# Seven block products in place of eight for the gate and up weights of 82 chunks

**Trace summary.** One profiled execution on the slowest core, in us unless ns is written; L12 is line 12 of the kernel. 1 busy time (PEld: TensorE's weight loads), 2 busy tenths in 40 slices (PEclk: granted clock), 3 DMA queues, 4 the chain that ended last, 5 costly groups with the idle time before them and its releaser, 6 DMA issues.

```text
span 2918.3 us, 47475 instructions; the slowest of 8 cores (2916.4 to 2918.3 us)
## 1 busy us (share of the span) xinstructions
PE 2879.5 (99%) x14660; PEld 1302.1 (45%) x14660; DVE 1425.0 (49%) x2311; ACT 1173.7 (40%) x1846; POOL 500.9 (17%) x479
## 2 busy tenths in 40 slices
PE   6999999999999999999999999999999999999998
PEld 2444454444444444444445444444444444444443
DVE  3445535453444455554453546555445355545346
ACT  3122365744656552321136664321114667431113
POOL 0012100332131321310010032320010123220001
PEclk9999999999999999999999999999999999999999
DMA  8973532263465537222222112522222221133222
GB/s 197 226 169 109 124 101 66 72 139 108 109 145 124 115 99 220 87 80 80 80 73 77 62 59 72 202 74 79 80 80 73 73 66 59 66 96 125 77 80 94
DMA packets 83326, 300.37 MB, mean 103 GB/s; under 512 B 9744, under 2 KB 9744, under 8 KB 82832
## 3 DMA queue, kind: packets, MB, share of 16 engines
q1 hardware_dynamic: 61216, 218.16, 22.5%
q0 software_dynamic: 21872, 79.18, 14.0%
HBM read 282.62 MB, written 68.68 MB: 120 GB/s over the span
## 4 chain that ended last, share of the span: by engine, by line
PE 92%; ACT 4%; issue 2%; DVE 1%; DMA 1%; POOL 0%; ACTq 0%; SPq 0%; DVEq 0%; POOLq 0%
PE ps L700 42%; PE ps L716 21%; PE ps L832 7%; PE ps L855 4%; PE ps L840 3%; PE ps L871 3%; PE ps L748 3%; PE ps L774 2%; PE ps L760 2%; PE ps L794 2%; ACT sb_hrs L1045 1%; ACT sb_hrs L1042 1%; PE ps L876 1%; PE ps L805 1%; DMA sb_ring<-w 0%
## 5 line engine op out<-in xcount | busy, mean ns | idle before, releaser
L700 PE MATMUL ps<-sb_xn,sb_ring 128*128 128x512 bf16 x5632 | 1251.1, 380 | 13.0 <-DMA sb_ring<-w 8.0
L700 PEld LDWEIGHTS ps<-sb_xn,sb_ring 128*128 128x128 bf16 x5632 | 540.1, 98 | 679.5 <-issue 51.3
L716 PE MATMUL ps<-sb_act,sb_ring 128*128 128x512 bf16 x2816 | 626.8, 379 | 0.0
L967 ACT ACTIVATE sb_th<-ps 128x512 f32<-128x512 f32 x224 | 133.7, 597 | 758.2 <-PE ps L700 758.2
L716 PEld LDWEIGHTS ps<-sb_act,sb_ring 128*128 128x128 bf16 x2816 | 269.8, 98 | 328.6 <-issue 10.9
L1194 DVE SCALAR_TENSOR_TENSOR sb_h<-ps,sb_h 128x512 f32<-128x512 f32 x384 | 265.0, 691 | 284.5 <-PE ps L716 283.8
L1150 DVE SCALAR_TENSOR_TENSOR sb_wg<-sb_th,ps 128x512 bf16<-128x512 f32 x224 | 154.1, 688 | 394.8 <-ACT sb_th L967 394.8
L553 POOL TENSOR_TENSOR sb_rstd<-sb_rstd,sb_P 128x512 f32<-128x512 f32 x144 | 188.3, 1318 | 682.8 <-ACT sb_P L926 682.8
L1066 ACT ACTIVATE sb_P<-ps 128x1024 bf16<-128x1024 f32 (+1 forms) x208 | 207.2, 996 | 216.1 <-PE ps L774 212.4
L832 PE MATMUL ps<-sb_xn,sb_ring 128*128 128x512 bf16 x1024 | 231.4, 379 | 0.0
L748 PE MATMUL ps<-sb_xn,sb_ring 128*128 128x512 bf16 x832 | 195.9, 379 | 0.0
(11 more groups left out here) (81 smaller groups left out, 2383.7 us busy)
## 6 DMA issues: line engine op xcount, KB each, us to landing
sb_ring<-wb SPq DMA_DIRECT2D x297, 512.0 KB, 3.3
sb_ring<-w POOLq DMA_DIRECT2D x99, 512.0 KB, 7.0
wb<-sb_ring SPq DMA_DIRECT2D x99, 512.0 KB, 5.1
out<-sb_h POOLq DMA_DIRECT2D x24, 512.0 KB, 3.3
sb_h<-x SPq DMA_DIRECT2D x16, 512.0 KB, 12.1
sb_h<-x POOLq DMA_DIRECT2D x16, 512.0 KB, 7.1
out<-sb_h POOLq DMA_DIRECT2D x16, 256.0 KB, 2.3
sb_ring<-p POOLq DMA_DIRECT2D x4, 512.0 KB, 5.6
```

Source lines behind the costliest of these rows:

```text
L700: mm = pe.matmul(b, lhsT=r[:, e, k, :], rhs=xn[n % 2][:, k, slab(s)], start=(k == 0), stop=(k == 7))
L716: mm = pe.matmul(b, lhsT=r[:, m % 2, c, :], rhs=act_b[:, 2 * c + s, :], start=(c == 0), stop=(c == nch - 1))
L967: act.activation(out=take_th(i % 2, s_wg, i + 1), in_=ps[2 * (i % 2)], func=AF.Tanh, scale=0.5).then_inc(s_th, 1)
```

**Old kernel.**

- median of 3 runs: 2919.27 us (2918.51 to 2919.41)
- the profiled execution: span of its slowest core, core 1: 2918.3 us (all cores: 2916.4 to 2918.3)
- TensorE matmul, weight load: busy 2879.5 us (99%), 1302.1 us (45%)
- VectorE, ScalarE, GpSimd: busy 1425.0 us (49%), 1173.7 us (40%), 500.9 us (17%)
- gate and up products (L700), 5632 matmuls: 42% of the chain that ended last
- down products (L716), 2816 matmuls: 21% of that chain
- cached weight units: 297 loads of 512 KB, 3.3 us from issue to landing
- data moved: 300.37 MB, mean 103 GB/s; 197 and 226 GB/s in the first two of 40 slices
- granted TensorE clock: 0.998 on every core

**Computes.**

```python
D_MODEL, D_FF = 1024, 2816
def swiglu_ffn(x, w_gu, w_down):
    g, u = jnp.split(x @ w_gu, 2, axis=-1)
    return (jax.nn.silu(g) * u) @ w_down

h = h + 0.5 * swiglu_ffn(rms_norm(h, ffn1_norm[i]), ffn1_w_gu[i], ffn1_w_down[i])
u = rms_norm(h, mix_norm[i])                  # shared by both attentions and the gates
# qkv = u @ w_in; chunked attention A (8 heads) and B (8 query heads, 2 kv heads), QK-norm
h = h + (sig(u @ w_gate_a) * (ya @ w_proj_a) + sig(u @ w_gate_b) * (yb @ w_proj_b)) @ w_out
h = h + 0.5 * swiglu_ffn(rms_norm(h, ffn2_norm[i]), ffn2_w_gu[i], ffn2_w_down[i])
h = h + sigmoid(rms_norm(h, ple_norm[i]) @ w_ple_gate[i]) * (p[i] @ w_ple_proj[i])
```

**Patch.** In the thirds of the list `WINO`, gate and up of a chunk are taken as one product of a 2x2 block matrix of weights (gate, up by the two halves of the 1024 inputs) and a 2x2 block matrix of activations (the two halves by the two slabs), in Winograd's form: seven block products of 4 matmuls, not eight. It needs four differences of activations for each block (`make_T`, into the attention's Q buffer) and four sums or differences of weights for each chunk (`make_sums`), which VectorE makes in the thirds `MAKES`; they are written back as units of their own, "s", and loaded again through the same ring. Partial results stay in PSUM and are read out between the products that are added on top. Silu is ScalarE's own function in these thirds. The down products begin with the first six or seven chunks of four outputs, before the last chunk is added.

```diff
+WINO = tuple((n, 0, T) for n in (2, 3) for T in range(3)) + ((1, 1, 0), (2, 1, 0)) + tuple(
+    (NPASS - 1, 1, T) for T in range(3))
+MAKES = tuple((1, 0, T) for T in range(3)) + tuple((0, 1, T) for T in range(3))
+P1, P2, P6, P7, P5, P4, P3 = range(7)
...
+def wino_order(T):
+    def when(g, p):
+        if g == 1:
+            return (3, 3.5, 7, 9, 13, 15, 19)[p]
+        return 7 * g + 2 * p
+    return sorted(((g, p) for g in range(nch_of(T)) for p in range(7)), key=lambda x: when(*x))
...
+def wino_banks(n, w, T, g):
+    base, j = 3 * wino_set(n, w, T, g), g // 2
+    return base + (j + 1) % 3, base + (j + 2) % 3, base + j % 3
+def down_banks(n, w, T):
+    if (n, w, T) not in WINO:
+        return (0, 1, 2, 3)
+    own = wino_set(n, w, T, nch_of(T) - 1)
+    other = 3 * (1 - own)
+    return other, other + 1, other + 2, wino_banks(n, w, T, nch_of(T) - 1)[1]
...
-        stream.extend((n, "gu", w, c) for c in range(c0, c1))
+        for c in range(*THIRDS[T]):
+            stream.append((n, "gu", w, c))
+            if (n, w, T) in WINO or (n, w, T) in MAKES:
+                stream.append((n, "s", w, c))
         stream.extend((n, "dn", w, T, mp) for mp in range(4))
...
+    T_all = Q[:, :, :].rearrange("p a b -> p (a b)").rearrange("p (j k t) -> p j k t", j=4, k=4)
+    c1, c2, c3 = tt, [hrs[i][:, :] for i in range(2)], [th[i][:, :] for i in range(2)]
...
+    def wait_slot(eng, V):
+        if FIRST[V]:
+            eng.wait_ge(s_wb[SLOT[V]], kept_until(V) * 16)
+        if source_of_made(V) is not None:
+            eng.wait_ge(s_made, made_until(source_of_made(V)) * 4)
+        if not made(V):
+            eng.wait_ge(*freed(V))
...
+            banks = down_banks(n, w, T)
+            ahead = 4 if (n, w, T) in WINO else 0
+            for d, (m, s) in enumerate(down_order(n, w, T)[:ahead]):
+                r = unit(n, "dn", w, T, m // 2)[:, 0:2 * nch * 128].rearrange(
+                    "p (a c n) -> p a c n", a=2, c=nch)
+                b = take(banks[d], s_hd, hd_at(n, w, T, m, s))
+                for c in range(nch - 1):
+                    if m == 0:
+                        pe.wait_ge(s_act, group_at(n, w, c0 + c, s))
+                    pe.matmul(b, lhsT=r[:, m % 2, c, :], rhs=act_b[:, 2 * c + s, :],
+                              start=(c == 0), stop=False, skip_group_check=True)
             for d, (m, s) in enumerate(down_order(n, w, T)):
...
+        def wino(n, w, T):
+            c0, first = THIRDS[T][0], wino_groups_before(n, w, T)
+            x, t = xn[n % 2], WINO_FFNS.index((n, w)) * 4
+            for g, p in wino_order(T):
+                i = first + g
+                raw = unit(n, "gu", w, c0 + g)[:, :].rearrange("p (a k n) -> p a k n", a=2, k=8)
+                own = unit(n, "s", w, c0 + g)[:, :].rearrange("p (a k n) -> p a k n", a=4, k=4)
+                kb, ka, kd = wino_banks(n, w, T, g)
+                fresh = T == 0 and g < 2
+                if p == P1:
+                    b = take(kb, s_l1, i + 1)
+                    for k in range(4):
+                        if fresh:
+                            pe.wait_ge(s_xn, norm_at(n, 2 * w, 0) * 8 + k + 1)
+                        mm = pe.matmul(b, lhsT=raw[:, 0, k, :], rhs=x[:, k, slab(0)], start=(k == 0),
+                                       stop=False, skip_group_check=True)
+                if p == P2:
+                    b = take(ka, s_g0, i + 1)
+                    for k in range(4):
+                        if fresh:
+                            pe.wait_ge(s_xn, norm_at(n, 2 * w, 0) * 8 + k + 5)
+                        mm = pe.matmul(b, lhsT=raw[:, 0, 4 + k, :], rhs=x[:, 4 + k, slab(0)],
+                                       start=(k == 0), stop=(k == 3))
+                if p == P6:
+                    pe.wait_ge(s_c1, i + 1)
+                    if fresh:
+                        pe.wait_ge(s_T, t + 2)
+                    for k in range(4):
+                        mm = pe.matmul(ps[kb], lhsT=own[:, 0, k, :], rhs=T_all[:, 1, k, :], start=False,
+                                       stop=False, skip_group_check=True)
+                if p == P7:
+                    b = take(kd, s_u0, i + 1)
+                    if fresh:
+                        pe.wait_ge(s_T, t + 3)
+                    for k in range(4):
+                        mm = pe.matmul(b, lhsT=own[:, 1, k, :], rhs=T_all[:, 2, k, :], start=(k == 0),
+                                       stop=False, skip_group_check=True)
+                if p == P5:
+                    pe.wait_ge(s_c2, i + 1)
+                    for k in range(4):
+                        mm = pe.matmul(ps[kb], lhsT=own[:, 2, k, :], rhs=T_all[:, 0, k, :], start=False,
+                                       stop=False, skip_group_check=True)
+                if p == P4:
+                    pe.wait_ge(s_c3, i + 1)
+                    if fresh:
+                        pe.wait_ge(s_T, t + 4)
+                    for k in range(4):
+                        mm = pe.matmul(ps[kd], lhsT=raw[:, 1, 4 + k, :], rhs=T_all[:, 3, k, :], start=False,
+                                       stop=(k == 3), skip_group_check=True)
+                if p == P3:
+                    pe.wait_ge(s_u1, i + 1)
+                    for k in range(4):
+                        mm = pe.matmul(ps[kb], lhsT=own[:, 3, k, :], rhs=x[:, 4 + k, slab(1)], start=False,
+                                       stop=(k == 3), skip_group_check=True)
+                mm.then_inc(s_wp, 1)
...
+        def wino(n, w, T, job):
...
+                act.wait_ge(s_y, n * 16)
+            for g, p in wino_order(T):
+                i, s = first + g, g % 2
+                before = acts + max(2 * g - 4, 0)
+                if p == P1:
+                    act.wait_ge(s_act, before + (g > 1))
+                    act.wait_ge(s_wp, product_at(n, w, T, g, P1))
+                    act.activation(out=c1[s], in_=ps[wino_banks(n, w, T, g)[0]],
+                                   func=AF.Copy).then_inc(s_c1, 1)
+                if p == P6:
+                    act.wait_ge(s_g0, i + 1)
+                    act.activation(out=c1[s], in_=c1[s], func=AF.Silu).then_inc(s_l0, 1)
+                    act.wait_ge(s_wp, product_at(n, w, T, g, P6))
+                    act.activation(out=c2[s], in_=ps[wino_banks(n, w, T, g)[0]],
+                                   func=AF.Copy).then_inc(s_c2, 1)
+                if p == P7:
+                    out = take_th(s, s_act, acts + 2 * g + 2)
+                    act.wait_ge(s_wp, product_at(n, w, T, g, P7))
+                    act.activation(out=out, in_=ps[wino_banks(n, w, T, g)[2]],
+                                   func=AF.Copy).then_inc(s_c3, 1)
+                if p == P3:
+                    act.wait_ge(s_act, before + 2 * (g > 1))
+                    act.wait_ge(s_wp, product_at(n, w, T, g, P3))
+                    act.activation(out=wg[s][:, :], in_=ps[wino_banks(n, w, T, g)[0]],
+                                   func=AF.Silu).then_inc(s_l1, 1)
...
+        def make_T(n, w, j):
+            x, t = xn[n % 2], WINO_FFNS.index((n, w)) * 4
+            B11, B12, B21, B22 = (x[:, 4 * k:4 * k + 4, slab(s)] for k in range(2) for s in range(2))
+            if j == 0:
+                dve.wait_ge(s_xn, norm_at(n, 2 * w, 1) * 8 + 8)
+                if w == 1 and n < NPASS - 1:
+                    dve.wait_ge(s_wp, product_at(n + 1, 0, 2, nch_of(2) - 1, P3))
+                else:
+                    dve.wait_ge(s_m3, (n + w) * 64)
+                dve.tensor_tensor(out=T_all[:, 0], in0=B12, in1=B11, op=ALU.subtract).then_inc(s_T, 1)
+            if j == 1:
+                dve.wait_ge(s_T, t + 1)
+                dve.tensor_tensor(out=T_all[:, 1], in0=B22, in1=T_all[:, 0],
+                                  op=ALU.subtract).then_inc(s_T, 1)
+            if j == 2:
+                dve.tensor_tensor(out=T_all[:, 2], in0=B22, in1=B12, op=ALU.subtract).then_inc(s_T, 1)
+            if j == 3:
+                dve.wait_ge(s_T, t + 2)
+                dve.tensor_tensor(out=T_all[:, 3], in0=B21, in1=T_all[:, 1],
+                                  op=ALU.subtract).then_inc(s_T, 1)
...
+        def make_sums(n, w, c, half):
+            R, U = PLACE[(n, "gu", w, c)], PLACE[(n, "s", w, c)]
+            m = (made_until(U) - 1) * 4
+            raw = ring[SLOT[R]][:, :].rearrange("p (a k) -> p a k", a=4)
+            own = ring[SLOT[U]][:, :].rearrange("p (a k) -> p a k", a=4)
+            if half == 0:
+                dve.wait_ge((s_wc if from_cache(R) else s_w)[SLOT[R]], loads_until(R) * 16)
+                wait_slot(dve, PRIOR[U])
+                dve.tensor_tensor(out=own[:, 2], in0=raw[:, 2], in1=raw[:, 3], op=ALU.add
+                                  ).then_inc(s_made, 1)
+                dve.tensor_tensor(out=own[:, 1], in0=raw[:, 0], in1=raw[:, 2], op=ALU.subtract
+                                  ).then_inc(s_made, 1)
+            else:
+                dve.wait_ge(s_made, m + 1)
```

(193 more changed lines are left out.)

13 lines of the change are left out of this document (7 added, 6 removed).

**Predicted.** The prediction took TensorE, busy for 99% of the span, to bound the kernel. It summed 2919.3 - 70.8 + 15 + 5 + 4 = 2872.5 us and predicted 2872 us, range 2856 to 2895 us.

**Effect.** Change in run time: -1.5%.

The kernel with the change takes 2876.77 us in the median, 42.5 us less than before. The ratio to the kernel before is 0.9848, with a 95% interval of 0.9812 to 0.9883: faster by about 1.5%. The forecast was 2872 us, in a range of 2856 to 2895 us. The profiled execution has a span of 2875.6 us on its slowest core, core 4, against 2918.3 us; the eight cores now lie between 2870.0 and 2875.6 us.

The account below looks back on a forecast made before the run.

Parts of the forecast that it names:

- the main term: In 82 chunks of the feed-forward thirds, 32 matmuls become 28: 328 fewer on TensorE, 70.8 us saved.
- "0.216 us each", all on the path: Gate and up matmuls in the plain thirds take 0.216 us each without a gap, so all 70.8 us shorten the kernel.
- No wait in the steady part: Inside changed thirds, a read-out under 1 us fits within the 2.6 us of three products, so TensorE never waits.
- Loads of 174 GB/s should hold: In changed thirds, weight loads rise to 1 MB per 6.04 us, 174 GB/s; expected to hold with less slack.
- 5 us for each of three starts, 15 us: At three block starts, VectorE's lag, four difference passes of 1.2 us and ScalarE's table load cost 5 us each.
- The table load in the same chain: At the three block starts, ScalarE's table load of 1.28 us comes in the chain with the activation differences.
- 0.5 us for the last chunk of each third, 5 us: In each of 11 thirds the last chunk has no partner, so its read-out shows: 0.5 us each, 5 us.
- 4 us for the weight sums beside attention: VectorE's weight sums beside attention, 44 chunks of about 1.7 us each, mostly hide; 4 us lost.
- the list of edges: Losses expected outside the steady part: block starts 15 us, last chunks of thirds 5 us, weight sums 4 us.
- The rival, each chunk's loads 1.2 us late: Two ring slots per chunk halve lookahead; 82 late chunks lose 98 us, about 2970 us; chance of slower 0.07.

**Why the prediction was right in the main term and 5 us short.**

The main cause: TensorE bounds the plain thirds, and the change takes 328 of its matmuls away, 70.8 us at the 0.2158 us of the chain. Taken out of the kernel before alone, four matmuls of each of the 82 chunks gave 71.5 us (2847.8 us). With all of the change but the same 32 matmuls to a chunk the kernel took 2941.4 us, slower than the 2919.3 us before. The measured gain of 42.5 us is that saving less about 28 us at the edges of thirds and blocks.

- **"0.216 us each", all on the path.** Right. The same pitch stands in the chain of the kernel after: 0.86 us to a product of four. The Trainium skill, page "TensorE: Matmul & The Clock Gate", section "Wait — 56ns, not 53.3ns?", gives 215.7 ns from start to start for 512 columns at the full clock; the traces agree, with 48.35 us for 224 matmuls before the change.
- **No wait in the steady part.** Right. From 1220 to 1250 us, inside a changed third, TensorE is busy for 30.0 of 30 us, VectorE for 17.6, ScalarE for 19.0. A read-out of 0.6 to 0.7 us has 2.6 us in which to be done, since two chunks alternate.
- **Loads of 174 GB/s should hold.** Right in the steady part: 188 GB/s moved there, and no wait for a weight unit within a chunk but one of 0.3 us.
- **5 us for each of three starts, 15 us.** The sum was nearly right (16.7 us), but its third part came about in another way. At two blocks the activation differences, four passes of 1.22 us on VectorE (1.2 had been estimated, though the row named for it, 0.444 us for 512 columns, gives 1.8 us if scaled by columns), are 4.0 of the 4.5 us that each start cost; with the passes shrunk to one column of each 512 the kernel took 2868.1 us, 8.4 us less, and the two waits nearly vanished. At the third block, the second feed-forward block of the last pass, the differences were not the last to arrive. On the slowest core TensorE waited 4.8 us for a unit of weight sums that its next product does not read, and came out of the wait at half its clock: 7.7 us in all. With that wait moved to the first product that reads the sums, the kernel took 2873.3 us, and the differences, hidden until then, stood there with 4.0 us of waits, at full clock. With the differences shrunk, the wait moved and the table loaded ahead, all at once, the three starts fell to 0.8, 0.8 and 1.2 to 1.4 us on the cores at full clock, the last chunks included.
- **The table load in the same chain.** True at two blocks. At the third ScalarE went from tanh to silu without a load. And the load mattered little: with VectorE out of the way, 0.3 us of TensorE's waiting was left at each of the two. The Trainium skill, page "ScalarE: Activation LUTs", section "Table sets: the hidden batching unit", says that copy and the like are in every set; the trace agrees, since the first copies of the block, at 1207.05 us, ran with no load before them and the load came with silu at 1213.89 us.
- **0.5 us for the last chunk of each third, 5 us.** Too small, and eleven times 0.5 us is 5.5 us. Four thirds of 8 chunks lose 0.8 us there, the six of 7 about 0.6 us in all with a short wait at their own start: 6.8 us, the eleventh being counted with its start. In those thirds of 8 the last chunk's copy for P4 stands in ScalarE's queue behind silu and two squares of a norm.
- **4 us for the weight sums beside attention.** The step had the wrong size: 0.0 us. VectorE spent 82 us on them (four passes of 0.43 to 0.54 us for each of 44 chunks), and the stretch from the start of the first of these thirds (at 263.7 us before, 263.4 us after) to that of the first changed third (1206.2 and 1205.9 us), which holds all 44 chunks, took 942.5 us in both.
- **What the sum did not have.** The step that failed is the list of edges, which ended at the third: it left out the down products. Behind six thirds the fifth output waits for the bank of the first, because four outputs now end within 0.9 us and VectorE takes 0.69 us each (3.1 us). In the last third TensorE stands 1.3 us for the square of the first output, which a norm's sum needs and which comes later than before for the same reason (1.65 us in all). These 4.8 us are about the distance from 2872 to 2876.8 us; the other misses cancel (1.8 us more at the edges and 1.7 us at the starts, against 4 us for the sums), and that they do is luck.
- **The rival, each chunk's loads 1.2 us late.** It named the right resource and the wrong place. One load in 82 chunks came late enough to matter, at the start of the third block, behind the stage that adds `p[i] @ w_ple_proj[i]`; one other cost 0.3 us on this core.

Why that one: the six ring slots are full with the six units of the stage before. The first chunk's weights, its sums and the second chunk's weights take slots that come free early; the second chunk's sums take the slot of the last unit, free only when that stage ends. The load was issued at 2607.02 us, with two more behind it, and took 6.1 us; TensorE's program asked for it at the chunk's first product, 1.5 us later.

**What to carry to other kernels.**

When an engine is busy for 99% of the span and the chain runs through it without a gap, count its instructions: here the saving came in full, and the price was paid where the overlap has no partner, at starts, last items and hand-overs. List all of these places, with the next stage and the end of the kernel, before summing. Put the wait for an operand before the instruction that reads it, not where its address is formed: here that alone was worth 3 us on the slowest cores, where the early wait was long and also cost clock, and 0.2 us on a core where it was short.

**What the runs showed of the hardware.**

- After TensorE had stood for 4.8 us at the start of the second block of the last pass it ran at 1.2 GHz for almost all of the stretch from 2612 to 2619 us, a granted clock of 0.53, and three products took 5.2 us in place of 2.6 us. With two waits of 2.9 and 1.1 us in its place the clock stayed at 1.00 there on seven of the eight cores. The length of a wait did not decide alone: the eighth core's clock fell behind its wait of 2.9 us, and so did that of cores 1, 3 and 5 of the change, behind waits of 2.8 to 3.2 us. The Trainium skill, page "TensorE: Matmul & The Clock Gate", section "What's actually happening", says that the array's clock is halved or whole according to how busy the engine has been of late; these rows agree. The eight spans lie between 2870.0 and 2875.6 us with the change and between 2869.4 and 2871.8 us with the wait moved.
- VectorE and ScalarE read a PSUM bank between products that go on adding to it, in 0.69 us and 0.60 us, which are the times of the same forms on finished banks before, and TensorE's pitch did not change.
- Differences of bf16 in SBUF took 1.22 us for 2048 columns and 0.43 us for 512, 0.52 ns a column above a fixed part.
